# A router done in two parts, with the overflow table behind the main table and index columns read in place

### Which function is being tuned?

```python
g_logits = (t @ router_group_w) + router_group_b           # 4 groups
g_idx = jnp.argmax(g_logits, axis=-1)
g_w = softmax(g_logits) at g_idx
e_logits = ((t @ router_expert_w) + router_expert_b).reshape(n_tok, 4, 8)
e_sel = e_logits of group g_idx
top_v, top_i = lax.top_k(e_sel, 2)
w = g_w * jax.nn.softmax(top_v, axis=-1)
expert_ids = g_idx[:, None] * 8 + top_i
for e in range(32):
    hdn = jax.nn.silu(t @ expert_w_gate[e]) * (t @ expert_w_up[e])
    y = y + combine[:, e:e + 1] * (hdn @ expert_w_down[e])
```

### Which lines change?

- The choice of experts is a function `choose(t0, t1)`. It is called for tiles 0 to 2 in the turn of tile 3, and for tiles 3 and 4 when the last logits are there. The places are counted in two products (`pos 0`, `pos 1`), in which PE also adds up the tiles before.
- In the last tile, each column block is added to the residual as it comes, and its sum of squares is taken in two pieces.
- The index table and the row table have 32 columns, one for each expert. The slot's weight is made in the same product as its row. The 19 overflow columns are made later, by a product of their own in the first expert.
- The three token tiles are zeroed after the last logits, not after the index table.
- Indirect DMAs read the table's column in place; only overflow blocks, whose column is known at run time, keep a copy.
- The dummy matmuls are 2, 4, 1 and 4 instead of 3, 8, 11 and 4.

```diff
@@ GpSimd
             def scatter_rows(e, n, index):
                 pool.wait_ge(y_ready, e + 1)
                 pool.sem_inc(scatters_begun, 1)
-                nc.gpsimd.tensor_copy(sidxc[n][:, :], sidx[:, col]).then_inc(sidxc_set, 1)
-                pool.wait_ge(sidxc_set, e + 1)
-                pool.sem_inc(scatters_begun, 1)
-                pool.indirect_dma_start(ys_dram[:, :], bass.IndirectOffsetOnAxis(ap=sidxc[n][:, :].bitcast(U32), axis=0), yb[n], None,
+                pool.indirect_dma_start(ys_dram[:, :], bass.IndirectOffsetOnAxis(ap=index.bitcast(U32), axis=0), yb[n], None,
...
-            dve.wait(pool, "idx")
             for n in range(2):
                 pool.wait_ge(s_hnw[n], 16 * (3 - n))
+            pool.wait_ge(tokens_zero, TOKS)
+            dve.wait(pool, "idx")
             for e in range(TOKS):
-                gather_block(slice(e, e + 1), e)
-                pool.wait_ge(tokens_zero, e + 1)
-                gather_rows(e, e + 1)
+                gather_rows(e, idx[:, e:e + 1])
@@ ScalarE
+            is_filled(sc, ("lg", CTX))
+            sc.wait_ge(none_set, 1)
+            for e in range(TOKS):
+                f(xg[e], none[0:SLOTS, 0:1].to_broadcast([SLOTS, D]), ACT.Copy).then_inc(tokens_zero, 1)
             dve.wait(sc, "diffs")
             act.done(f(rdiff, rdiff, ACT.Exp), "rexp")
...
-            is_filled(sc, ("idx",))
-            sc.wait_ge(none_set, 1)
-            for e in range(TOKS):
-                f(xg[e], none[0:SLOTS, 0:1].to_broadcast([SLOTS, D]), ACT.Copy).then_inc(tokens_zero, 1)
@@ VectorE
+            def choose(t0, t1, part):
...
+                group_max(gl, g_max, g_hot, g_at, t0, t1, NG)
+                link(v.tensor_tensor(rows(em, t0, t1), el, by_group(g_hot), ALU.mult))
+                link(v.tensor_reduce(rows(es, t0, t1), rows(em, t0, t1).rearrange("p t g j -> p t j g"), AX, ALU.add))
+                group_max(rows(es, t0, t1), m1, hot1, at1, t0, t1, EPG)
+                link(v.scalar_tensor_tensor(rows(es2, t0, t1), rows(hot1, t0, t1), -3.0e38, rows(es, t0, t1), ALU.mult, ALU.add))
+                group_max(rows(es2, t0, t1), m2, hot2, at2, t0, t1, EPG)
+                link(v.tensor_tensor(rows(both, t0, t1), rows(hot1, t0, t1), rows(hot2, t0, t1), ALU.add))
+                o = rows(oo, t0, t1).rearrange("p t (g j) -> p t g j", g=NG)
+                dve.done(v.tensor_tensor(o, by_group(g_hot), by_expert(both), ALU.mult), ("OO", part))
...
+            def place_picks(t0, t1, part):
+
+                job, nt = ("pos", part), t1 - t0
+                is_filled(dv, job)
+                place = bk(job)[:, 0:nt * NE].rearrange("p (t e) -> p t e", e=NE).unsqueeze(1).to_broadcast([P, 2, nt, NE])
+                link(v.tensor_tensor(products[:, :, t0:t1], hot[:, :, t0:t1], place, ALU.mult))
+                link(v.tensor_reduce(pick_p[:, :, t0:t1], products[:, :, t0:t1], AX, ALU.add))
+                ins = v.tensor_tensor(oh_slot[:, :, t0:t1], kiota[:, 0:SLOTS].unsqueeze(1).unsqueeze(1).to_broadcast([P, 2, nt, SLOTS]),
+                                      pick_p[:, :, t0:t1].unsqueeze(3).to_broadcast([P, 2, nt, SLOTS]), ALU.is_equal)
...
+                    if t == CTX:
+                        dv.wait_ge(s_x2[t], 16)
+                        is_drained(dv, job)
+                        dve.done(v.tensor_tensor(X[:, t, cc], X[:, t, cc], mt[t % 2][:, cc], ALU.add), ("x2", t, n))
+                    if t == CTX and n == 2:
+                        act.wait(dv, "ss2part")
+                        link(mean_square(ss_part[:, :], ss_part[:, :], D))
...
+                    if t == EARLY:
+                        is_drained(dv, job)
+                        choose(0, EARLY, 0)
+            dv.wait_ge(s_hnw[1], 16 * 2)
+            place_picks(0, EARLY, 0)
             job = ("lg", CTX)
             is_filled(dv, job)
             drains(v.tensor_tensor(lgt[:, CTX, :], bk(job)[:, 0:36], rbias, ALU.add), job)
             is_drained(dv, job)
+            choose(EARLY, TILES, 1)
+            place_picks(EARLY, TILES, 1)
...
             dv.wait_ge(s_hnw[0], 16 * 3)
+            link(v.tensor_tensor(sca_w_hot[:, :, :, 0:NE], hot, spread(sca, NE), ALU.mult))
...
+            dve.done(v.tensor_scalar(idx[:, 0:NE], bk(job)[0:SLOTS, 0:NE], float(NOWHERE), None, ALU.add), "idx")
...
+            def overflow_slots():
+                dv.wait_ge(over_filled, 1)
@@ TensorE
-            keep_warm(3)
+            dve.wait(te, ("OO", 0))
+            ps = starts(("pos", 0))
...
+            keep_warm(2)
             router(CTX)
...
+            keep_warm(4)
+            dve.wait(te, ("OO", 1))
...
+            keep_warm(1)
             dve.wait(te, "onehots")
             ps = starts(("idx",))
...
             gate_up(0, 0, 0, None)
             turn_tokens(1, 1, 1, 16, None)
+            dve.wait(te, "overhots")
+            for n in range(2 * TILES):
+                k, t = n // TILES, n % TILES
+                mm(bank[5][0:SLOTS, 0:MAX_OVER], oh_slot[:, k, t], over_rhs[:, n, 0:MAX_OVER],
+                   start=(n == 0), stop=(n == 2 * TILES - 1))
...
             turn_hidden(0, 0, None)
...
+                if e == 1:
+                    te.wait_ge(over_slots, 1)
                 down(e, e % 2, e % WEIGHTS, e - 1 if e >= 2 else None)
```

More of the change, by code:

```diff
@@ L217, in build @@
         ident = sb("ident", [P, P])
[L218 to L229, removed]
         onorm = [sb(f"onorm{n}", [P, 4, P]) for n in range(2)]
         idx = sb("slot_tokens", [SLOTS, BLOCKS], I32)
-        idxc = [sb(f"slot_tokens_now{n}", [SLOTS, 1], I32) for n in range(TOKS)]
+        idxc = [sb("slot_tokens_now", [SLOTS, 1], I32)]
         sidx = sb("slot_rows", [P, BLOCKS], I32)
-        sidxc = [sb(f"slot_rows_now{n}", [P, 1], I32) for n in range(2)]
+        sidxc = [sb("slot_rows_now", [P, 1], I32)]
+        ss_part = sb("context_squares", [P, 1])
         pickw = sb("pick_weights", [P, 2, TILES])
@@ L351, in build, with scratch, take @@
         st1, st2, st3 = small(4), small(4), small(4)
[L353 to L357, removed]
+        def scratch(area):
+            used = [0]
+            def take(*shape):
+                n = 1
+                for v in shape:
+                    n *= v
+                ap = area[:, used[0]:used[0] + n]
+                used[0] += n
+                assert used[0] <= area.shape[1]
+                return ap if len(shape) == 1 else ap.rearrange("p (a b) -> p a b", a=shape[0]) if len(shape) == 2 else \
+                    ap.rearrange("p (a b c) -> p a b c", a=shape[0], b=shape[1])
+            return take
+        rsmall = scratch(S[:, 0:728])
+        rpick = scratch(A[:, 9 * UNIT:9 * UNIT + D])
+        rslot = scratch(G[:, 4 * D:5 * D])
+        rlast = scratch(G[:, rk0 + 440 + TILES * 36:5 * 4 * T])
+        rdiff = rsmall(TILES * (NG + 1))
+        hot = rpick(2, TILES, NE)
+        late = A[:, 9 * UNIT + 2 * TILES * NE:9 * UNIT + D]
+        oo, gat_hot = rpick(TILES, NE), rpick(2, TILES, NE)
+        over_rhs = late[:, 0:2 * TILES * 3 * MAX_OVER].rearrange("p (n a) -> p n a", a=3 * MAX_OVER)
+        oh_slot = rslot(2, TILES, SLOTS)
+        sca_w_hot = G[:, 3 * D:3 * D + 2 * TILES * 2 * NE].rearrange("p (k t e) -> p k t e", k=2, e=2 * NE)
+        picked = rslot(2 * TILES * NE)
         bank = [ctx.enter_context(nc.psum_tensor(f"bank{n}", [P, 512], F32)) for n in range(8)]
@@ L451, in build @@
                 dve_order += ["modr"]
-        dve_order += [k for t in range(TILES) for k in (("x2", t), ("ms2", t), ("hn", t))]
-        dve_order += ["diffs", "OO", "onehots", "rowhots", "idx", "sidx", "weighthots", "dest"]
-        act_order += [("ss2", t) for t in range(TILES)] + ["rexp"]
+        dve_order += [k for t in range(CTX) for k in (("x2", t), ("ms2", t), ("hn", t))]
+        dve_order += [("OO", 0)] + [("x2", CTX, n) for n in range(4)] + [("ms2", CTX), ("hn", CTX)]
+        dve_order += [("OO", 1), "diffs", "onehots", "idx", "rowhots", "sidx", "overhots", "dest"]
+        act_order += [("ss2", t) for t in range(CTX)] + ["ss2part", ("ss2", CTX), "rexp"]
         pool_order += [("rs2", t) for t in range(TILES)]
@@ L968, in _ @@
             for t in range(TILES):
-                dve.wait(sc, ("x2", t))
                 if t >= 2:
                     dve.wait(sc, ("hn", t - 2))
-                act.done(f(mt[t % 2], X[:, t, :], ACT.Square, accum_out=ss[:, t:t + 1]), ("ss2", t))
+                if t < CTX:
+                    dve.wait(sc, ("x2", t))
+                    act.done(f(mt[t % 2], X[:, t, :], ACT.Square, accum_out=ss[:, t:t + 1]), ("ss2", t))
+                else:
+                    dve.wait(sc, ("x2", t, 2))
+                    act.done(f(mt[t % 2][:, 0:3 * ITEM], X[:, t, 0:3 * ITEM], ACT.Square, accum_out=ss_part[:, :]), "ss2part")
+                    dve.wait(sc, ("x2", t, 3))
+                    act.done(f(mt[t % 2][:, 3 * ITEM:], X[:, t, 3 * ITEM:], ACT.Square, accum_out=ss[:, t:t + 1]), ("ss2", t))
```

(147 more changed lines are left out.)

155 lines of the change are left out of this document (68 added, 87 removed).

### What did one profiled run look like?

How to read it: one execution, slowest core, us unless ns; L and a number is a source line. 1 busy time by engine, 2 the same in 40 slices (tenths; PEclk the granted TensorE clock), 3 DMA queues, 4 the chain that set the end, 5 groups by cost and what they waited for, 6 DMA issues and landing times. The chain is left out here.

```text
span 819.6 us, 10844 instructions
## 1 busy us (share of the span) xinstructions
PE 720.8 (88%) x4297; PEld 465.3 (57%) x4297; DVE 387.7 (47%) x782; ACT 155.8 (19%) x257; POOL 210.6 (26%) x239
## 2 busy tenths in 40 slices
PE   3999999999999999999999998799998776878730
PEld 0755555568888656677888875455554433444410
DVE  0371397986767767557643336513322112111237
ACT  2230422112322126112101111121111110001002
POOL 1500045542333002112300000224444223322213
PEclk9999999999999999999999999999999999999975
DMA  9954303633133444224468119869999999999955
GB/s 349 355 177 153 110 1 104 202 107 103 60 113 99 142 127 147 84 84 120 167 244 359 52 58 367 318 207 372 386 376 377 390 395 391 384 388 393 379 198 239
DMA packets 74307, 186.02 MB, mean 227 GB/s; under 512 B 10012, under 2 KB 47044, under 8 KB 65296
## 3 DMA queue, kind: packets, MB, share of 16 engines
q1 hardware_dynamic: 62688, 159.94, 53.0%
q0 software_dynamic: 6144, 12.83, 4.8%
q10 hardware_dynamic: 5424, 12.55, 4.0%
HBM read 174.48 MB, written 17.10 MB: 234 GB/s over the span
## 5 line engine op out<-in xcount | busy, mean ns | idle before, releaser
L1638 PE MATMUL bank<-weights_x_h 128*128 128x128 f32 (+3 forms) x672 | 188.0, 440 | 1.7 <-DVE weights_x_h L1084 1.4
L1638 PEld LDWEIGHTS bank<-weights_x_h 128*128 128x128 f32 (+1 forms) x672 | 102.4, 189 | 88.3 <-issue 86.3
L1858 PE MATMUL bank<-qkv_gates_tables,attention 128*64 128x256 f32 x480 | 61.7, 415 | 16.0 <-DMA qkv_gates_tables<-in_expert_w_up 15.2
L1453 DVE TENSOR_TENSOR attention<-attention,bank 128x128 f32<-128x128 f32 x32 | 9.2, 288 | 136.6 <-ACT attention L997 136.6
L1628 PE MATMUL bank<-weights_x_h 128*128 128x256 f32 x320 | 70.3, 380 | 0.0
L1628 PEld LDWEIGHTS bank<-weights_x_h 128*128 128x128 f32 x320 | 60.4, 190 | 9.3 <-DVE attention L1102 0.8
L1858 PE MATMUL bank<-weights_x_h,attention 128*64 128x256 f32 x416 | 50.9, 400 | 15.1 <-DMA weights_x_h<-in_expert_w_up 15.1
L1804 PE MATMUL bank<-weights_x_h 128*128 128x256 f32 x256 | 59.4, 395 | 0.0
L1858 PEld LDWEIGHTS bank<-qkv_gates_tables,attention 128*64 128x64 f32 x480 | 36.8, 149 | 36.6 <-DMA qkv_gates_tables<-in_expert_w_up 16.7
L640 POOL TENSOR_TENSOR small<-small 128x1 f32<-128x1 f32 (+1 forms) x20 | 15.7, 785 | 153.1 <-DVE small L1038 153.1
L1804 PEld LDWEIGHTS bank<-weights_x_h 128*128 128x128 f32 x256 | 50.8, 199 | 7.4
(11 more groups left out here) (286 smaller groups left out, 990.0 us busy)
## 6 DMA issues: line engine op xcount, KB each, us to landing
weights_x_h<-in_w_ada SPq DMA_DIRECT2D x24, 1024.0 KB, 7.4
qkv_gates_tables<-in_expert_w_gate SPq DMA_DIRECT2D x15, 1024.0 KB
qkv_gates_tables<-in_expert_w_up SPq DMA_DIRECT2D x15, 1024.0 KB
qkv_gates_tables<-in_expert_w_down SPq DMA_DIRECT2D x15, 1024.0 KB
weights_x_h<-in_w_in SPq DMA_DIRECT2D x14, 1024.0 KB, 8.6
weights_x_h<-in_expert_w_gate SPq DMA_DIRECT2D x13, 1024.0 KB
weights_x_h<-in_expert_w_up SPq DMA_DIRECT2D x13, 1024.0 KB
weights_x_h<-in_expert_w_down SPq DMA_DIRECT2D x13, 1024.0 KB
```

The source lines that it names most:

```text
L1638: ins = mm(ps[0:m, 0:hi - lo], wt[:, k, c * m:(c + 1) * m], hT[:, k, lo:hi], start=(k == 0), stop=(k == KC - 1))
L1858: ins = mm(bank[2 + n][j * SLOTS:(j + 1) * SLOTS, 0:2 * P], xte[n][:, k, :], exgu[b][:, :, k, j * P:(j + 1) * P], start=(k == 0), stop=(k ...
```

### How long did it take before?

| what | before |
|---|---|
| time, median of 3 | 821.0 us |
| the profiled execution: time, span | 821.39 us, 819.6 us |
| PE busy | 720.8 us (88%) |
| DVE busy | 387.7 us (47%) |
| POOL busy | 210.6 us (26%) |
| DMA | 186.02 MB, mean 227 GB/s |
| last tile's hn rows, write to DRAM | issued at 497.1 us, landed 9.6 us later |
| index table's last matmuls end, row table read by VectorE | 520.5 us, 521.7 us |
| first tokens turned on PE | 531.7 us |
| last expert's gate and up product starts | 777.3 us |
| DMA share and rate, 552 to 620 us | 1.02, 378 GB/s |

### What happened to the run time?

New time over old: 0.9889, so faster.

The changed kernel takes 811.47 us (median of 4 runs, 810.42 to 812.56), the kernel before 820.87 us on the same chips (median of 4, 819.97 to 821.13). The ratio is 0.9889 with a 95% interval of 0.9873 to 0.9904: 9.4 us, 1.1%, faster. The profiled execution has a span of 809.0 us against 819.6 us; 0.7 us of that difference lies ahead of the first expert load behind the projection (490.03 us before, 489.30 us after).

A forecast was written before the change was run, and what follows sets the result against it. The prediction took the expert stage's weight stream as the limit. Holes of 11.8 us plus 1.1 us at the last scatter summed to 12.9 us, so 808.1 us; with likely loss in the last hole, 808.5 us, range 805.5 to 812.5.

The forecast's parts named there:

- the holes give back 11.8 us: Weight stream, 528 to 548 us: idle DMA time before expert 0 is multiplied, 11.8 us, counted as regained by starting expert 0 earlier.
- expert 0 is finished near 533 us: Expert 0, after the shortened choice chain: first turn near 517 us instead of 531.7, finished near 533 us, 14 us earlier.
- 1.1 us at the last scatter: Kernel end: last scatter no longer waits for its index copy, 0.20 us plus 0.90 us behind it, 1.1 us.
- The feared way to a slower time: VectorE queue: tiles 0 to 2 work delays last tile some 6 us, late gathers; end near 824 us; slower 0.03.

### Why was the prediction right, and where its sum was too large?

I forecast 808.5 us, in a range of 805.5 to 812.5, from a sum of 12.9 us; the kernel takes 811.5 us, and 9.4 us were gained. The direction and the mechanism were right; two terms were too large. The holes in the weight stream, put at 11.8 us, gave about 9.5, and the last scatter, put at 1.1 us, gave 0.35; together that is the 9.9 us by which the way from the first expert load to the end became shorter in the profiled executions.

**The main cause.** In the kernel before, seven weight slots stand full at about 528 us, and the weight stream, which limits everything behind it, waits for expert 0 to free the first. The change lets that happen earlier: gate and up of expert 7 are issued at 528.65 us instead of 536.97, its down weights at 538.12 instead of 547.23, and the DMA share between 528 and 548 us rises from a mean of 0.41 to 0.98. With nothing changed but eleven dummy matmuls put ahead of expert 0 (about 10 us), the kernel took 821.8 us, as much as the kernel before (821.2 us in the same series): the whole gain hangs on when expert 0 runs.

**Where the earlier start comes from.** About half of it comes from the overflow arithmetic that no longer stands ahead of the first blocks' index table. With its 14 VectorE instructions put back in front, the kernel took 818.2 us and expert 0 was done 6.4 us later: 4.5 us are the instructions. The other 1.9 us are a TensorE that stood idle for 4.74 us and then ran at 0.50 (1.2 GHz), which the kernel before did not do, since its 11 dummy matmuls in that place kept the clock at 1.00; they are not to be counted as a gain of the change. With the early choice of three tiles taken back the kernel took 815.0 us; its trace shows 2 us later, the medians 4 to 5. The early choice lowers the width of instructions that are nearly all fixed cost (0.18 to 0.20 us over five tiles, 0.17 over two), not their number. These two do not make up the 11.4 us by which the chain from the last logits to the last dummy matmuls became shorter. What is left, about 5 us, would be the tables with 32 columns instead of 51 and the slot's weight made in the product of its row; no run put those back, so their share is not shown.

**The step "the holes give back 11.8 us".** This was the mis-sized term. I took the idle share between 528 and 548 us as time that comes back in full. With the last tile's sum of squares made in one piece again, expert 0 was done another 3.7 us earlier and no hole was left in that stretch, and yet the kernel took 810.9 us, the same as the changed kernel within its interval; from the first load behind the projection to the end it needed 319.4 us against 329.6 before. So closing every hole there gives 10.2 us in all, the last scatter included, and not 12.9. An earlier hole does not explain the rest. Between 508 and 516 us the DMA share is 0.74 after and 0.88 before, 1.1 us: the loads for the sixth and seventh slot wait for the last tile's residual rows to be written, and that write landed at about 510.3 us, 0.5 us later than before, though the loads ahead of it had begun 0.7 us earlier. But with the sum in one piece again this hole is back at its old size (0.90 busy from 16 to 27 us behind the first load, as before, against 0.81 in the changed kernel), and the end came only 0.3 us earlier. What the traces do show is that a busy stream is not always a fast one. In the first 62 us from the first load, all queues together, the kernel before moved 289 GB/s at a busy share of 0.77, the changed one 344 at 0.95, the one without the split 346 at 0.98. That is 3.4 and 3.5 MB more than before; at the 385 to 388 GB/s at which the next 198 us run in all three, they are worth 8.8 and 9.2 us, near the 9.5 and 9.9 us by which the last expert's first product came earlier, while 13 us of idle time had been closed in the second. From 488 to 550 us the weight queue alone moved 14.93 MB in 62.0% of the engines' time before, 388 GB/s while busy, and 18.18 MB in 79.5% after, 369 GB/s; at the old rate the same bytes would have needed 2.4 us less. The gathers now go into the full stream, where they fell partly into the holes before. That they are the reason for the lower rate was not isolated by a run.

On this the Trainium skill (DMA: Bandwidth & Descriptors, Queues, rings and completion order) says that each DMA engine takes turns between the queues that have work, a whole packet at a time. The trace agrees in so far as a gather takes 7.4 us to land in the median of 32, and only 3.9 us where it was issued at 536.98 us, beside the one hole left; no run here shows the turns themselves.

**The step "expert 0 is finished near 533 us".** It was finished at 538.1 us. The shortened chain had been counted with the split row sum of the last tile as a gain, but the last logits came at 503.72 us instead of 501.24. The split of the last tile's sum of squares backfired: ScalarE makes the first piece only behind its copies for the tile before, VectorE waits 4.15 us for it, and the last block is evicted at 491.87 us although PE was done with it at about 489.1. PE then stood idle for 2.2 us, the granted clock fell from 1.00 (2.4 GHz) to 0.50 (1.2 GHz) for the stretch from 500 to 508 us, the last logits took 3.60 us instead of 1.95, and the keep-warm matmuls behind them were still running 1.7 us after the choice of experts was ready for PE. This is the kind of fall that the Trainium skill describes (TensorE: Matmul & The Clock Gate, What's actually happening): the clock follows how busy the array has just been. The trace agrees, and with two more keep-warm matmuls in front the clock of that stretch was 1.00. The step also left out the gather: the first one was issued at 514.46 us and took 8.7 us to land, so even dummy matmuls at full clock could hardly have let PE turn the first tokens before 523.2 us, and they were turned at 523.38. But neither repair made the kernel faster: 811.9 us with the extra dummies, and 810.9 us without the split, where expert 0 was finished at 533.3 us, as forecast. The error of 5 us in this step cost almost nothing, because only about 1 us of hole was left to win.

**The step "1.1 us at the last scatter".** The kernel before needed 1.21 us from the last expert's rows to the start of the scatter, the changed one 0.86: 0.35 us. I had read the wait behind the copy from a scatter in the middle of the loop and added all of it, but an engine that has just been waiting on a semaphore does not start its indirect DMA at once either. In the changed kernel, too, 0.86 us pass between the rows and the scatter. With all index copies put back the kernel took 812.2 us; that part of the change is worth about 1 us at most, within the scatter of the runs.

**The feared way to a slower time** did not come: the 25 instructions for tiles 0 to 2 sit ahead of the last tile's evictions on VectorE from 479.03 to 484.81 us, but VectorE had caught up with PE before the last block was ready.

### What carries over to other kernels?

When a prefetch ring stands full ahead of a stage, the time to gain in front of that stage is not the length of the chain that is cut, but the time for which the stream is dry; once it never is, further cuts have no effect (3.7 us earlier gave 0.3 us here). Size such a gain by bytes that can be moved in the stretch at the rate of the new mix of transfers, not by idle share alone: here 13 us of idle time gave 3.5 MB, or 9.2 us. In a chain of many small instructions, take instructions out of the chain, as the deferral did (4.5 us for 14 of them); making all of them narrower gave 2 us by the trace and 4 to 5 by the medians. And where a run puts such instructions back, look at what the clock did meanwhile before its whole loss is booked on them.

### What was not expected?

- A small VectorE instruction costs 0.17 us on 16 elements per partition and 0.20 us on 40.
- An idle stretch of 2.2 us on PE that followed a thinly filled one was followed by 8 us at 0.50; the dummy matmuls meant to hold the clock then ran at it and held up the real ones behind them in the queue (eight instructions in 5.26 us instead of 3.62).
- The first three gathers took 9.5 us in the median to land in the full stream, so the dummy matmuls of 5.66 us in front of the first turn hid a wait: with two more dummy matmuls ahead of the last logits and the chain 2 us shorter, PE waited 2.02 us for those tokens instead.
